# Expert weights in 16 KB runs, an up projection over four banks, and all low parts on VectorE

### Which function is being tuned?

```python
def moe(h, router_w, router_b, w_up, b_up, w_down, b_down):
    ...
    logits = (xt @ router_w + router_b).astype(jnp.float32)
    top_vals, top_idx = lax.top_k(logits, TOP_K)          # 4 of 32
    gates = jax.nn.softmax(top_vals, axis=-1)
    ...
    def expert_block(args):
        e, xb = args
        hu = xb @ w_up[e] + b_up[e]                       # 1024 -> 2048
        g = jnp.minimum(hu[:, :D_FF], SWIGLU_LIMIT)
        lin = jnp.clip(hu[:, D_FF:], -SWIGLU_LIMIT, SWIGLU_LIMIT)
        glu = g * jax.nn.sigmoid(SWIGLU_ALPHA * g)
        return ((lin + 1.0) * glu) @ w_down[e] + b_down[e]  # 1024 -> 1024
```

### What does the change do?

The experts' weights are read so that partition p holds eight neighbouring rows of a matrix, 16 KB of each slot in one run, where before there were runs of 2 KB (up) and 4 KB (down). The columns of the tokens and the hidden values are put in the matching order (`by8`, `of8`). A piece of the up projection now holds all 2048 columns of one group of 128 rows, so four banks are summed side by side and are all complete with the last piece; the activation function follows for both halves together (`dve_hidden`). All low parts are written by VectorE. ScalarE and VectorE work three pieces ahead, where they worked two ahead. ScalarE copies both halves of the down projection's output. The overflow list is made in four parts, behind experts 12 to 15, five entries to an instruction. The diff is cut to its core; the overflow block is changed in the same way.

```diff
+    def rows8(key, w, q):
+
+        items.append((key, lambda slot: [(slot[:, :], w.rearrange("(p r) n -> p (r n)", p=128)[:, 4096 * q:4096 * q + 4096])]))
...
-            for q, c0 in enumerate((0, 1024, 512, 1536)):
-                kcols(("e", e, q), io["exp_w_up"][e], c0, c0 + 512)
+            for q in range(4):
+                rows8(("e", e, q), io["exp_w_up"][e], q)
         if e:
             for q in range(2):
-                kcols(("e", e - 1, 4 + q), io["exp_w_down"][e - 1][512 * q:512 * q + 512, :], 0, 1024)
+                rows8(("e", e - 1, 4 + q), io["exp_w_down"][e - 1], q)
     for l in range(2):
...
-    sg_, sl_, ss_ = ms[2:5]
+    sg_, sl_, ss_ = ms[2:4], ms[4:6], [C("dwa", 0, 512), rstd]
     vq, vq2 = ms[4], ms[5]
-    pm = Ring(banks[0:7])
-    tb = banks[7]
-    rings.append(pm)
+    pu, pd, pm = Ring(banks[0:4]), Ring(banks[4:6]), Ring(banks[6:8])
+    rings += [pu, pd, pm]
     NP = 12 * NE
     ov, oa, og_ = Steps(sems, "o.dve"), Steps(sems, "o.act"), Steps(sems, "o.pool")
 
+    LIST_AT = [12, 13, 14, 15]
...
-    def on_pool(n):
-        return n % 6 == 5
-
     def lo(n):
-        return ("m.loP" if on_pool(n) else "m.loV"), n
+        return "m.loV", n
 
     for n in range(0, NP, 2):
         spent[piece_key(n)] = [lo(n), lo(n + 1)]
+
+    def by8(x, hf):
+
+        return x[:, :].rearrange("p (j c) -> p j c", j=8)[:, :, 64 * hf:64 * hf + 64]
+
+    def of8(x):
+        return x[:, :].rearrange("p (c j) -> p j c", j=8)
 
     def new_tables(e):
         n = 8 * (e // 8) + 8 + 2 * (e % 8)
         return [n, n + 1] if e % 8 < 4 and n < NE else []
+
+    def up_cols(q):
+
+        c0 = 1024 * (q % 2) + 512 * (q // 2)
+        return slice(c0, c0 + 512)
...
-    def pe_table(e, n):
-        if n % 8 == 0 and n:
-            e.wait_ge(*on("m.idx", n // 8 - 1))
-        e.wait_ge(*on("m.hot", n))
-        for blk in range(NB):
-            ins = mm(e, tb[:, 2 * (n % 8):2 * (n % 8) + 2], hot[n % 2][:, blk_(blk)], vals[:, blk, n, :], blk == 0, blk == 3)
-        ins.then_inc(up("m.tab", n), 1)
+    def pe_tables(e, ns):
+
+        b, was = pm.take(("tab", ns[0]), [("m.idx", ns[-1])])
+        room(e, was)
+        for c, n in enumerate(ns):
+            e.wait_ge(*on("m.hot", n))
+            for blk in range(NB):
+                ins = mm(e, b[:, 2 * c:2 * c + 2], hot[n % 2][:, blk_(blk)], vals[:, blk, n, :], blk == 0, blk == 3)
+            ins.then_inc(up("m.tab", n), 1)
...
             e.wait_ge(*on("m.bias"))
-        for hf in range(2):
-            for gl in range(2):
-                q = 2 * hf + gl
-                b, was = pm.take(("up", 4 * n + q), [("m.g" if gl == 0 else "m.l", 2 * n + hf)])
-                room(e, was)
-                c0 = 1024 * gl + 512 * hf
-                mm(e, b[:, :], selb[:, n:n + 1].to_broadcast([96, 128]), bsp[:, c0:c0 + 512], True, False)
-                for pc in range(2):
-                    p = up_at(n) + 2 * q + pc
-                    wh = whi[p % 4][:, :].rearrange("p (k n) -> p k n", k=4)
-                    wl = wlo[p % 4][:, :].rearrange("p (k n) -> p k n", k=4)
-                    e.wait_ge(*on(*lo(p)))
-                    for k in range(4):
-                        ins = three(e, b[:, :], xs[:, 1024 * pc:1024 * pc + 1024], k, wh[:, k, :], wl[:, k, :], False,
-                                    pc == 1 and k == 3)
-                    ins.then_inc(up("m.pc", p), 1)
+        bs = []
+        for q in range(4):
+            b, was = pu.take(("up", 4 * n + q), [("m.g" if q % 2 == 0 else "m.l", 2 * n + q // 2)])
+            room(e, was)
+            mm(e, b[:, :], selb[:, n:n + 1].to_broadcast([96, 128]), bsp[:, up_cols(q)], True, False)
+            bs.append(b)
+        for k in range(8):
+            p = up_at(n) + k
+            if k == 4 and new_tables(n):
+                pe_tables(e, new_tables(n))
+            e.wait_ge(*on(*lo(p)))
+            for q in range(4):
+                c = up_cols(q)
+                ins = three(e, bs[q][:, :], xs[:, 1024 * (k // 4):1024 * (k // 4) + 1024], k % 4, whi[p % 4][:, c],
+                            wlo[p % 4][:, c], False, k == 7)
+            ins.then_inc(up("m.pc", p), 1)
 
     def pe_turn_h(e, n):
         for hf in range(2):
             b, was = pm.take(("h", 2 * n + hf), [("m.hl", 2 * n + hf)])
             room(e, was)
-            e.wait_ge(*on("m.act", 2 * n + hf))
+            e.wait_ge(*on("m.act", 2 * n + 1))
             for k in range(4):
                 ins = e.transpose(b[:, blk_(k)], ac[:, 512 * hf + 128 * k:512 * hf + 128 * k + 128], ident)
             ins.then_inc(up("m.hT", 2 * n + hf), 1)
 
     def pe_down(e, n):
-        b0, was0 = pm.take(("o0", n), [("m.oA", n)])
-        b1, was1 = pm.take(("o1", n), [("m.oV", n)])
+        b0, was0 = pd.take(("o0", n), [("m.oA", n)])
+        b1, was1 = pd.take(("o1", n), [("m.oA", n)])
...
-        act_piece(e, 0)
-        act_piece(e, 1)
+        for p in range(3):
+            act_piece(e, p)
         for n in range(NE):
+            for pc in range(1 if n > 1 else 0, 9 if n else 8):
+                act_piece(e, up_at(n) + pc + 3)
             for hf in range(2):
-                for pc in range(4):
-                    act_piece(e, up_at(n) + 4 * hf + pc + 2)
-                if n or hf:
-                    e.wait_ge(*on("m.act", 2 * n + hf - 1))
+                if n:
+                    e.wait_ge(*on("m.act", 2 * n + hf - 2))
                 e.wait_ge(*on("m.g", 2 * n + hf))
-                act(e, ss_[:, :], sg_[:, :], ACT.Sigmoid, scale=1.702).then_inc(up("m.sig", 2 * n + hf), 1)
+                act(e, ss_[hf][:, :], sg_[hf][:, :], ACT.Sigmoid, scale=1.702).then_inc(up("m.sig", 2 * n + hf), 1)
...
-        for pc in range(4):
-            act_piece(e, down_at(n) + pc + 2)
+        for pc in range(1, 5 if n < NE - 1 else 1):
+            act_piece(e, down_at(n) + pc + 3)
         if n:
             e.wait_ge(*on("og", n - 1))
         e.wait_ge(*on("m.pc", down_at(n) + 3))
-        act(e, og[:, 0:512], pm.at(("o0", n))[:, :], ACT.Copy).then_inc(up("m.oA", n), 1)
+        for c in range(2):
+            ins = act(e, og[:, 512 * c:512 * c + 512], pd.at((f"o{c}", n))[:, :], ACT.Copy)
+        ins.then_inc(up("m.oA", n), 1)
...
-    def dve_overflow_list(e):
-        q = ms[5]
-        fl, inc, q2 = q[:, 0:96], q[:, 96:192], q[:, 192:288]
-        tt(e, fl.rearrange("p (a e) -> p a e", a=3), bcm(cnt[:, :], 3, 32), C("thr").rearrange("p (a e) -> p a e", a=3),
-           ALU.is_gt).then_inc(v.up(), 1)
+    def dve_overflow_list(e, part):
+
+        fl, inc, code = st[:, 128:224], st[:, 224:320], C("code").rearrange("p (o e) -> p o e", o=1)
+        if part == 0:
+            tt(e, fl.rearrange("p (a e) -> p a e", a=3), bcm(cnt[:, :], 3, 32), C("thr").rearrange("p (a e) -> p a e", a=3),
+               ALU.is_gt).then_inc(v.up(), 1)
+            e.wait_ge(*v.last())
+            e.tensor_tensor_scan(inc, ones[:, 0:96], fl, 0.0, ALU.mult, ALU.add).then_inc(v.up(), 1)
+            e.wait_ge(*v.last())
+            e.tensor_copy(ovi[0:1, 31:32], inc[0:1, 95:96]).then_inc(v.up(), 1)
+            e.wait_ge(*v.last())
+            tt(e, inc, inc, fl, ALU.mult).then_inc(v.up(), 1)
+            return
+        o = 5 * part - 5
+        q = sl_[1][:, 0:480].rearrange("p (o e) -> p o e", o=5)
         e.wait_ge(*v.last())
-        e.tensor_tensor_scan(inc, ones[:, 0:96], fl, 0.0, ALU.mult, ALU.add).then_inc(v.up(), 1)
+        e.wait_ge(*on("m.act", 2 * LIST_AT[part] + 1))
+        tt(e, q, bcm(inc, 5, 96), bc(C("ob", o + 1, o + 6), 5, 96), ALU.is_equal).then_inc(v.up(), 1)
         e.wait_ge(*v.last())
-        e.tensor_copy(ovi[0:1, 31:32], inc[0:1, 95:96]).then_inc(v.up(), 1)
+        tt(e, q, q, code.to_broadcast([128, 5, 96]), ALU.mult).then_inc(v.up(), 1)
         e.wait_ge(*v.last())
-        tt(e, inc, inc, fl, ALU.mult).then_inc(v.up(), 1)
-        for ob in range(NOV):
-            e.wait_ge(*v.last())
-            ts(e, q2, inc, float(ob + 1), ALU.is_equal).then_inc(v.up(), 1)
-            e.wait_ge(*v.last())
-            tt(e, q2, q2, C("code"), ALU.mult).then_inc(v.up(), 1)
-            e.wait_ge(*v.last())
-            red(e, ovl[:, ob:ob + 1], q2, ALU.add).then_inc(v.up(), 1)
+        red(e, ovl[:, o:o + 5], q, ALU.add).then_inc(v.up(), 1)
         e.wait_ge(*v.last())
+        if part < 3:
+            return
...
-    def dve_half(e, n, hf, bg, bl, pg, pl, name):
-
-        k = 2 * n + hf
-        e.wait_ge(*on(name + "pc", pg))
-        ts(e, sg_[:, :], bg[:, :], 7.0, ALU.min).then_inc(up(name + "g", k), 1)
-        e.wait_ge(*on(name + "pc", pl))
-        ts(e, sl_[:, :], bl[:, :], 7.0, ALU.min, -7.0, ALU.max).then_inc(up(name + "l", k), 1)
-        e.wait_ge(*on(name + "l", k))
-        stt(e, sl_[:, :], sl_[:, :], 1.0, sg_[:, :], ALU.add, ALU.mult).then_inc(v.up() if name == "m." else ov.up(), 1)
-        e.wait_ge(*(v.last() if name == "m." else ov.last()))
-        e.wait_ge(*on(name + "sig", k))
```

(151 more changed lines are left out.)

### What does the profiler show before the change?

One profiled execution on the slowest core, in us unless ns is written; L12 is line 12 of the kernel. 1 busy time (PEld: TensorE's weight loads), 2 busy tenths in 40 slices (PEclk: granted clock), 3 DMA queues, 4 the chain that ended last, 5 costly groups with the idle time before them and its releaser, 6 DMA issues.

```text
span 3346.3 us, 34695 instructions
## 1 busy us (share of the span) xinstructions
PE 2941.5 (88%) x13127; PEld 2197.1 (66%) x13127; DVE 2113.4 (63%) x2966; ACT 1427.4 (43%) x1804; POOL 621.1 (19%) x267
## 2 busy tenths in 40 slices
PE   3996898599999979999999967978899989799998
PEld 1445664477777767777777745866677767566776
DVE  4236632699899889988888845375444434645443
ACT  1134221266666656666666632333233223423331
POOL 0202500023333323333333220100000200000002
PEclk7996559699999989999999987988899999889999
DMA  6222202289999979999999945211110221201111
GB/s 231 76 89 76 81 21 83 105 320 338 336 335 339 335 282 325 333 335 338 345 331 340 334 161 206 78 62 51 51 51 26 101 101 65 76 26 51 51 51 51
DMA packets 249246, 584.34 MB, mean 175 GB/s; under 512 B 7824, under 2 KB 19088, under 8 KB 247408
## 3 DMA queue, kind: packets, MB, share of 16 engines
q1 hardware_dynamic: 235568, 531.91, 44.5%
q0 software_dynamic: 11888, 41.30, 3.2%
q10 hardware_dynamic: 1616, 8.82, 0.7%
HBM read 565.23 MB, written 25.69 MB: 177 GB/s over the span
## 4 chain that ended last, share of the span: by engine, by line
PE 53%; DVE 24%; ACT 9%; DMA 7%; issue 6%; POOL 0%; ACTq 0%; DVEq 0%; POOLq 0%; SPq 0%
PE ps L149 51%; DVE t_wl L153 9%; DMA t_w<-in_exp_w_up 5%; ACT t_wh L169 5%; DVE t_ms L161 2%; PE ps L2076 1%; DVE t_ms L157 1%; DVE t_a L161 1%; DVE t_xt L153 1%; DVE t_s L2675 1%; DMA t_yl<-yrd 1%; ACT t_s L169 1%; ACT L169 1%; ACT t_a L169 1%; DVE t_cst L153 1%
## 5 line engine op out<-in xcount | busy, mean ns | idle before, releaser
L149 PE MATMUL ps<-t_wh,t_xt 128*128 128x512 f32 x3168 | 1058.2, 407 | 88.5 <-DVE t_wl L153 66.9
L153 DVE TENSOR_TENSOR t_wl<-t_w,t_wh 128x2048 fp32r<-128x2048 f32 x330 | 820.6, 2535 | 92.7 <-ACT t_wh L169 92.7
L149 PEld LDWEIGHTS ps<-t_wh,t_xt 128*128 128x128 f32 x3168 | 598.4, 189 | 257.2 <-issue 51.2
L169 ACT ACTIVATE t_wh<-t_w 128x2048 fp32r<-128x2048 f32 x396 | 731.4, 1917 | 27.8 <-DMA t_w<-in_exp_w_up 12.3
L149 PE MATMUL ps<-t_wl,t_xt 128*128 128x512 f32 x1584 | 625.0, 395 | 0.0
L153 POOL TENSOR_TENSOR t_wl<-t_w,t_wh 128x2048 fp32r<-128x2048 f32 x66 | 347.4, 5263 | 551.2 <-ACT t_wh L169 551.2
L149 PE MATMUL ps<-t_hh,t_ph 128*128 128x512 f32 x800 | 331.0, 414 | 28.7 <-DVE t_hl L153 22.5
L149 PEld LDWEIGHTS ps<-t_wl,t_xt 128*128 128x128 f32 x1584 | 299.3, 189 | 65.5
L149 PE MATMUL ps<-t_hl,t_ph 128*128 128x512 f32 x800 | 323.5, 404 | 0.0
L149 PE MATMUL ps<-t_hh,t_pl 128*128 128x512 f32 x800 | 322.8, 403 | 0.0
L153 POOL TENSOR_TENSOR t_pl<-t_w,t_ph 128x1024 fp32r<-128x1024 f32 (+1 forms) x32 | 76.0, 2375 | 1128.6 <-ACT t_ph L169 1128.6
(11 more groups left out here) (375 smaller groups left out, 3978.2 us busy)
## 6 DMA issues: line engine op xcount, KB each, us to landing
t_w<-in_exp_w_up SPq DMA_DIRECT2D x132, 2048.0 KB, 9.1
t_w<-in_exp_w_down SPq DMA_DIRECT2D x66, 2048.0 KB, 9.3
t_w<-in_w_in SPq DMA_DIRECT2D x27, 2048.0 KB, 7.7
t_w<-in_ada_w SPq DMA_DIRECT2D x12, 2048.0 KB, 8.1
t_w<-in_w_out SPq DMA_DIRECT2D x6, 2048.0 KB, 7.6
t_yl<-yrd POOLq DMA_DIRECT2D x8, 1024.0 KB, 15.8
t_w<-in_cmp_w SPq DMA_DIRECT2D x4, 2048.0 KB, 7.8
xd<-t_xT ACTq DMA_DIRECT2D x2, 2048.0 KB, 7.0
```

The lines of the kernel that those rows point to most:

```text
L149: return e.matmul(out, lhsT, rhs, start=start, stop=stop, skip_group_check=True)
L153: return e.tensor_tensor(out, a, b, op)
L169: return e.activation(out, a, f, bias=bias, scale=scale, accum_out=acc)
```

### How fast was the old version?

| | before |
|---|---|
| median time | 3348.84 us |
| the profiled execution: its time, its span | 3348.12 us, 3346.3 us |
| TensorE matmul busy | 2941.5 us (88%) |
| VectorE busy | 2113.4 us (63%) |
| ScalarE busy | 1427.4 us (43%) |
| GpSimd busy | 621.1 us (19%) |
| 330 low parts on VectorE, 128 x 2048 | 820.6 us, 2535 ns each |
| 66 low parts on GpSimd, 128 x 2048 | 347.4 us, 5263 ns each |
| 396 high parts on ScalarE, 128 x 2048 | 731.4 us, 1917 ns each |
| mean DMA rate over the span | 177 GB/s |

### What was expected?

TensorE's 36.5 us an expert plus waits for low parts were taken as the bound, VectorE as the next limit. From 3349 us, 54 for the experts and 12 for the list gave near 3280 us, range 3230 to 3325.

### What happened to the run time?

Run time stayed within half a per cent, up by 0.45%.

The changed kernel takes 3364.62 us, the median of 5 runs (3362.01 to 3366.82), beside 3349.99 us for the kernel before in the same runs. The ratio is 1.0045 with a 95% interval of 1.003 to 1.006: it is slower, by about 15 us. The profiled executions have spans of 3364.9 and 3346.3 us.

A forecast was written before the change was run, and what follows sets the result against it.

The forecast's parts named there:

- VectorE's load: Expert loop: VectorE, the next limit after TensorE, gains two low parts of 2.28 us, ends near 35 us an expert.
- operations that get shorter without GpSimd beside them: VectorE, each expert: gives back about 2.6 us on ten low parts, about 2 us on two scalar-tensor-tensors.
- the lookahead hides most of the activation function: Expert loop: third piece of lookahead hides most; last down piece 1.5 to 2 us late; 38.2 us an expert.
- the overflow block would change by little: Overflow block, named together with the router: little change, no term in the sum.
- the forecast had 66: Experts and overflow list: 54 us less over 32 experts, plus 12 us back from the list.
- The list gave its gain: Overflow list in four parts: most of 14 us come back, say 12, and TensorE's clock stays up.
- The transfers: DMA, expert loop: 359 GB/s possible at full share, about 353 asked for; longer runs at least not lower this.
- The rival that I called the strongest: VectorE: low parts stay at 2545 ns without GpSimd; 41.5 us an expert, 3390 us in all; slower given 0.09.
- its other condition: Up projection: four banks ending together, with VectorE asked for about 40 us, make an expert some 41.5 us.

### Why was the prediction wrong?

The forecast was 3280 us (3230 to 3325), faster with a chance of 0.88. The changed kernel took 3364.62 us against 3349.99, 0.45% slower.

The main cause is the place of the activation function. In the change all four banks of the up projection end together, so VectorE does the whole function in one block of about 6.1 us once the last up piece is done, and in its program this block stands in front of the low part that the down projection's last piece needs. The trace of the changed kernel shows TensorE waiting for that one low part in each of experts 1 to 30: 74.3 us in all, 2.5 us each, counted by the starts of the matmuls. With that low part written ahead of the activation function, and no other difference, the kernel took 3309.02 us, 56 us less; with that low part alone given to GpSimd it took 3307.93 us.

The kernel before waited about as long in experts 1 to 30, outside the overflow list: 75 us, but in 77 waits of at most 1.7 us. It had no time at the low clock there. So what made the experts slower than before, and not only slower than forecast, is, by the trace, the low clock that goes with the long waits: 56.3 us of it in experts 1 to 30, worth at most 26 us by the spacing of the matmuls (below). No run varied the clock alone.

Point by point:

- **VectorE's load was forecast nearly rightly.** Two more low parts an expert were to be paid by a copy that goes and by operations that get shorter without GpSimd beside them, for a load near 35 us an expert. The low part went from 2545 to 2298 ns, the scalar-tensor-tensor from 1706 to 680, and VectorE's busy time stayed at 2118 us (2113 before). From 1300 to 1600 us it comes to 36 us an expert; the 1.1 us above the forecast are the two products with a stride. The load was not the limit: with another low part of twelve given to GpSimd, that of the fourth up piece, the kernel took 3376.06 us, no less.
- **The step that failed is the sentence that the lookahead hides most of the activation function and the last down piece comes 1.5 to 2 us late, for 38.2 us an expert.** The wait was named, and its smallest value was right: it is 1.8 us in an expert of the changed kernel without anything else in its way, and that expert takes 38.15 us. But only five of experts 1 to 30 did. Their mean was 40.25 us, 2.1 more, against 39.74 before outside the list. Three things add to the same path that I had not put into the sum:
  - In eleven of the thirty experts TensorE also makes two token tables, 16 small matmuls in the middle of the up projection. They were there before, but cost only 0.3 us (39.9 beside 39.6), since TensorE waited anyway. On a path that ends on TensorE they cost 1.8 us (39.95 beside 38.15), 0.7 on average.
  - The activation function began 2.2 us behind the up projection on average and not 1.6, because ScalarE often had to wait for the transfer of the last down weights first. That is 0.6 us of wait on average. A slot of these weights needed 10.4 us from issue to landing; that VectorE's late block frees the slots late, and so causes this, is argued and not shown by a run.
  - The long waits lower TensorE's clock. The granted clock fell to 1.2 GHz for 61.4 us in experts 0 to 30, in short stretches at or just behind the waits. Before it did so only once, for 17.1 us, behind the overflow list, although many short waits of 0.6 to 1.3 us were there too. In such a stretch matmuls of 512 columns start every 0.43 us instead of every 0.23. So I estimate that it costs at most 28 us, up to 0.9 us an expert. With the low part moved ahead it is 13.7 us of low clock.
- **The products with a stride were left out of the sum.** They take a median of 1236 ns instead of 692, in the very block that stands on the path. Without the stride the kernel took 3324.29 us, 40 us less for 36 us of shorter instructions.
- **Where no down projection covers the block, it is exposed as a whole.** I wrote that the overflow block would change by little and had no term for expert 0. Expert 0 took 38.0 us instead of 29.1, expert 31 with the last two down projections 52.4 instead of 48.2, the overflow block 68.8 instead of 62.2: 19.7 us more in all. With the low part moved ahead, experts 1 to 30 took 1145.5 us instead of the 1208.4 of the kernel before, 63 us less where the forecast had 66. That kernel still took 3309.02 us and not 3280, since expert 0, expert 31 and the overflow block took 22 us more than before. In the chain of waits of the changed kernel the overflow block goes through the transfer of the last slot, its high and low part and then the whole function, before TensorE turns the hidden values:

```profile
1981.30 9.60 DMA t_w<-in_exp_w_down
...
1990.98 1.93 ACT t_wh L169
...
1992.94 2.29 DVE t_wl L153
1995.23 2.39 DVE t_ms L157 x4
...
1999.85 1.08 DVE t_ac L153
...
2000.98 1.13 PE ps L1376 x4
```

  In the kernel before, TensorE's own work led up to the second half of the function alone, which took 2.15 us where the block above takes 5.7:

```profile
1956.17 24.84 PE ps L149 x99
...
1981.03 0.70 DVE t_ms L157
...
1982.48 0.70 DVE t_ac L153
...
1983.23 0.67 PE ps L1368 x4
```

  That accounts for 3.6 of the block's 6.6 us; the rest was not traced to a cause.

- **The list gave its gain where it was forecast.** Expert 14 took 38.1 us instead of 56.0. This is what hides the loss: 17.9 us came back there, and 17.1 us went in the other 29 experts. (In the kernel before, the same list in parts gave back only 7 us; in its trace the last part delays expert 16, which takes 47.5 us.)
- **The transfers were forecast rightly as no first limit, and too modestly.** With the short runs in the changed kernel it took 3383.96 us, so the long runs save 19 us: at the same 335 GB/s (1300 to 1600 us) the DMA's share was 0.84, and 0.93 in the kernel before.
- The rival that I called the strongest, low parts that stay at 2545 ns, did not come true. The kernel got slower with low parts of 2298 ns. What did come true is its other condition, the four banks that end together.

On the stride, the Trainium skill has a matching rule: "SBUF — State Buffer", in the section on the DMA port swizzle, says that SBUF is read in lines of 16 bytes and that accesses which move to a new line each time pay for it. The stride here is 32 bytes, and the trace agrees, with 1236 ns beside 692; no run separates the strided reads from the write in runs of 64, which went with them. On the clock, "TensorE: Matmul & The Clock Gate" of the Trainium skill, in the section on HAM oscillation, tells of a kernel whose waits between bursts of matmuls throw the clock back and forth, and it puts the loss at half of the throttled time. By that page an estimate for the 61.4 us here would be 31 us; the spacing of the matmuls in the rows gives at most 28.

What stays open: how the 56 us of the moved low part divide between the wait itself (about 46 us less) and the clock (48 us less at the low level, at most 22 us). The two overlap.

### What carries over to other kernels?

When a change makes several results end together, the work that follows them becomes one block on its engine. Look at what is queued behind that block in the same engine's program, and who needs it first: here one low part of 2.3 us, needed before the block's own result, had to go ahead of it. A free engine-microsecond is worth nothing at the wrong place: one low part of twelve given away lost 11 us in one position and gained 57 us in another. And price an expert at the mean of its kinds (with tables, with a late transfer, at the low clock), not at the best one.

### What did the runs show of the hardware?

- A VectorE product of 128 x 512 fp32 took 692 ns with both inputs contiguous, and a median of 1236 ns (1074 to 1299) with both inputs read at a stride of eight elements and the output written in eight runs of 64 for each partition.
- VectorE's scalar-tensor-tensor of 128 x 512 fp32 took 680 ns in the changed kernel, and 1706 and 1809 ns on average in the two kernels where GpSimd wrote a low part near it. The low part on VectorE took 2298 ns in the changed kernel and 2545 in the kernel before.
- In the kernel before, 58 waits of 0.6 to 0.7 us and 17 of 1.3 us left TensorE's granted clock at 1.00. In the changed kernel one wait of 1.7 to 3.7 us in each of 30 experts went with a stretch at 1.2 GHz in 13 of them: with the ten longest, and with three of the twenty shorter ones.
- Loads of 2 MB moved 335 GB/s at a DMA share of 0.84 in runs of 16 KB, and 332 GB/s at 0.88 with only the runs put back to 2 and 4 KB.
